# Expert weights of a mixture-of-experts stage: three transfers per expert, or one transfer of one contiguous row per partition

## The chip, the cores and the metric

The kernel runs on one core of a Trainium2 chip. The metric is the device time of one execution in microseconds (us), as the median of several runs. All data are float32.

## What is computed

The kernel computes one layer of a hybrid decoder trunk for 1024 tokens of width 1024: an adaLN modulation, a mixing part (RWKV-7 scan, stick-breaking attention, pooling), and then a mixture-of-experts feed-forward part, which is what matters here. A router chooses 6 of 64 experts for each token; the assignments are sorted by expert and padded to blocks of 128 rows, and each block goes through its expert:

```
def expert_block(args):
    tok, wts, e = args
    xb = h_pad[tok]
    yb = (jax.nn.silu(xb @ w_gate[e]) * (xb @ w_up[e])) @ w_down[e]
    return yb * wts[:, None]

y = lax.map(expert_block, (slot_tok.reshape(n_blocks, MOE_BLOCK),
                           slot_w.reshape(n_blocks, MOE_BLOCK), block_e))
return jax.ops.segment_sum(y.reshape(cap, D), slot_tok, num_segments=T + 1)[:T]
```

`w_gate[e]` and `w_up[e]` are 1024 x 256 and `w_down[e]` is 256 x 1024, so an expert has 3 matrices of 1 MiB each. With these inputs there are 80 blocks over the 64 experts: where an expert has more than 128 rows, its second block uses the weights that are already there.

## The kernel before

The program has several stages, one after the other: front, attention, RWKV, pooling, output projection with the second norm, routing, experts, final norm. The router leaves a table `btab` in SBUF with, for each block, its expert, its slot of the weight ring, and a flag "new" that is set where the block is the first of its expert.

The expert stage holds a ring of `WBUF = 4` slots: `wgu` (per partition and slot 8 x 512 floats: for each of the 8 values of k, 256 of gate and then 256 of up) and `wd` (per partition and slot 2 x 1024 floats). Every engine runs its own loop over the blocks, in rounds of four (`q` is the block number modulo 4), and waits for the others by semaphores:

- **SyncE** (SP, L1811 to L1827) reads the expert, the slot and the flag, waits until the down projection of the block that last used the slot is over (`down_done`), and issues three transfers on its queue, each under the condition "new": gate and up by L1822, down by L1825. Each adds 16 to `w_in[q]`, whether its data are moved or not. It runs three blocks ahead of TensorE.
- **GpSimd** (POOL, L1852 to L1876) does, for each block in this order: wait for rows_done, copy token numbers and weights (L1860, L1861), issue an indirect gather of 128 rows of 4 KB from `hpad` into `xb` (L1864, rows that are wanted two blocks later), copy the output row numbers (L1868), wait for VectorE's result `y`, issue an indirect scatter with addition of 128 rows of 4 KB into `accd` (L1872), and **wait until that scatter has landed** (`added`, the line after it). Only then come the next block's gather and scatter. Two scatters may hit the same row of `accd`, hence the wait.
- **TensorE** (PE, L1904 to L1936): gate and up for block b (L1915, 16 matmuls in the profile), the 8 transposes of the rows of the next block (L1883, wait for the gather's semaphore `x_in`), the down projection of the block before (L1927), and the transposes of the hidden values (L1935).
- **ScalarE** and **VectorE** do the sigmoid, the products, the copies out of PSUM, and `y` (L2004), for which VectorE waits until the scatter of the block before the last has landed (`add_done`, since `y` has two buffers).

At the start of the stage ScalarE's queue loads and stores the 8 row tiles of the residual (L1943, L1946), beside which the first weights are fetched.

Of the kernel before, what the change touches and what calls it, by code (L numbers as in the profile page):

```python
# [25 lines left out]
P = 128  # L26
# [46 lines left out]
def build(nc, ins, out, known, stop=None, dump=None):  # L73
    f = {k: v for k, v in ins.items()}
    T = f["x"].shape[1]
    D = f["x"].shape[2]
    DK = D // P
    TT = T // P
    HALF = 512
# [10 lines left out]
    NE = f["w_router"].shape[2]  # L90
    TOPK, NG, TOPG = 6, 8, 4
    EG = NE // NG
    FD = f["w_exp_gate"].shape[3]
    FK = FD // P
    NB = (T * TOPK + NE * P) // P
    RSCALE = 2.5
    WBUF = 4
# [5 lines left out]
    def sem(name):  # L103
        return top.enter_context(nc.semaphore(name))

    def at_ctx(ctx, name, shape, dt=F32):
        return ctx.enter_context(nc.sbuf_tensor(name, shape, dt))
# [66 lines left out]
    cond = at_ctx(early, "cond", [P, DK])  # L174
# [40 lines left out]
    with ExitStack() as s:  # L215
# [13 lines left out]
        @block.sync  # L229
        def _(sp):  # L230
            for i in range(TT):
                sp.dma_start(xt[i], f["x"][0][i * P:(i + 1) * P, :]).then_inc(x_in[i], 16)
            for k in range(DK):
                if k >= WA:
                    sp.wait_ge(Vn.sem, Vn.at(f"ada{k - WA}"))
                sp.dma_start(wada[k % WA][:].rearrange("p g n -> p (g n)"), w_k[:, k, 0:2 * D]).then_inc(ada_in[k % WA], 16)
            sp.wait_ge(Sn.sem, Sn.at(f"xT{TT - 1}"))
            sp.wait_ge(Vn.sem, Vn.at(f"xT{TT - 1}"))
            sp.dma_start(xTd, xT[:].rearrange("p k t -> p (k t)")).then_inc(xT_saved, 16)
            load_sb(sp, 0)  # L240
            load_late(sp, 0)
            load_late(sp, 1)
# [126 lines left out]
    with ExitStack() as s:  # L369
        names = "qkv"  # L370
        w, w_in = sbw, sbw_in
# [296 lines left out]
    with ExitStack() as s:  # L668
# [14 lines left out]
        w_in = {n: sem(f"lp_w{n}_in") for n in tiles}  # L683
# [162 lines left out]
    with ExitStack() as s:  # L846
        pc = {n: cur[:, x:x + 1] for x, n in enumerate(PRM)}
        w, w_in = rww, rw_in
# [423 lines left out]
    wr = at_ctx(mid, "wr", [P, DK, NE])  # L1272
    wg = at_ctx(mid, "ws_g", [P, DK, FD])
    wu = at_ctx(mid, "ws_u", [P, DK, FD])
    brow = at_ctx(mid, "rt_b", [P, NE])
# [161 lines left out]
    actT, wd = mixT[:, 0:FK, :], mixT[:, FK:2 * FK, :]  # L1437
    with ExitStack() as s:
# [30 lines left out]
        slot = at_ctx(s, "rt_slot", [P, TT])  # L1469
# [13 lines left out]
        w_in = rt_in  # L1483
# [269 lines left out]

    GU = 2 * FD
    wd_sh = wd
# [1 line left out]
    gfin = at_ctx(fin, "fi_gfin", [P, D])  # L1757
    g_in = sem("fi_g_in")
    with ExitStack() as s:
        wgu = at_ctx(s, "ex_wgu", [P, WBUF, DK, GU])  # L1760
        wd = at_ctx(s, "ex_wd", [P, WBUF, FK, D])
        xb = [at_ctx(s, f"ex_x{b}", [P, D]) for b in range(4)]
        xbT = [at_ctx(s, f"ex_xT{b}", [P, DK, P]) for b in range(2)]
        sig = at_ctx(s, "ex_sig", [P, FD])
        hid = at_ctx(s, "ex_hid", [P, FD])
        hidT = at_ctx(s, "ex_hidT", [P, FK, P])
# [4 lines left out]
        w_in = [sem(f"ex_w{b}_in") for b in range(4)]  # L1771
# [19 lines left out]
        gate = mixT[:, 2 * FK, :]  # L1791
# [9 lines left out]
        def n_blocks(eng):  # L1801
            return eng.value_load(btab[0:1, 3, 0:1], min_val=1, max_val=NB)

        def table(eng, row, column, top_):

            return eng.value_load(btab[0:1, column, bass.ds(row, 1)], min_val=0, max_val=top_)

        @block.sync
        def _(sp):
            n = n_blocks(sp)  # L1810
            with sp.Fori(0, ROUNDS) as i:  # L1811
                with sp.If(i * 4 <= n):
                    for q in range(4):
                        b = i * 4 + q
                        with sp.If(b < n):
                            e = table(sp, b + 1, 0, NE - 1)
                            slot = table(sp, b + 1, 1, WBUF - 1)
                            new = table(sp, b + 1, 2, 1)

                            sp.wait_ge(down_done, b * 2 + 2)  # L1820
                            for x, nm in enumerate(("w_exp_gate", "w_exp_up")):
                                sp.dma_start(wgu[:, bass.ds(slot, 1), :, x * FD:(x + 1) * FD].rearrange("p b k n -> p (b k) n"),  # L1822
                                             f[nm][0][bass.ds(e, 1)].rearrange("e (p k) n -> (e p) k n", k=DK),
                                             cond=new > 0).then_inc(w_in[q], 16)
                            sp.dma_start(wd[:, bass.ds(slot, 1), :, :].rearrange("p b k n -> p (b k n)"),  # L1825
                                         f["w_exp_down"][0][bass.ds(e, 1)].rearrange("e (p k) n -> (e p) (k n)", k=FK),
                                         cond=new > 0).then_inc(w_in[q], 16)  # L1827

            sp.dma_start(gfin[:], f["g_final"].rearrange("(a d) -> a d", a=1).to_broadcast([P, D])).then_inc(g_in, 16)
# [48 lines left out]
        @block.tensor  # L1878
        def _(pe):
            def rows_T(q):  # L1880

                for k in range(DK):
                    last = nc.tensor.transpose(bank[k // 4][:, (k % 4) * P:(k % 4 + 1) * P], xb[q][:, k::DK], ident[:])  # L1883
                return last
            n = n_blocks(pe)

            for j in range(DK):
                last = nc.tensor.matmul(bank[j // 4][:, (j % 4) * P:(j % 4 + 1) * P],
                                        mod[:, GT_F, j:j + 1].to_broadcast([P, P]), ident[:], start=True, stop=True)
            last.then_inc(gate_T, 1)  # L1890

            pe.wait_ge(rt_in["d"], 16)
            for i in range(TT):
                for h in range(2):
                    if i >= 3:
                        pe.wait_ge(sh_gated, 2 * (i - 3) + h + 1)
                    for fk in range(FK):
                        last = nc.tensor.matmul(bank[2 + 2 * (i % 3) + h][:], actT[:, fk, i * P:(i + 1) * P],
                                                wd_sh[:, fk, h * HALF:(h + 1) * HALF], start=(fk == 0), stop=(fk == FK - 1))
                    last.then_inc(sh_done[h], 1)  # L1900
            pe.wait_ge(x_in[0], 16)
            pe.wait_ge(gate_done, 2)
            rows_T(0).then_inc(first_rows, 1)
            pe.wait_ge(sh_gated, 2 * TT)  # L1904
            with pe.Fori(0, ROUNDS) as i:
                with pe.If(i * 4 <= n):
                    for q in range(4):
                        b, q3 = i * 4 + q, (q + 1) % 4
                        with pe.If(b < n):
                            slot = table(pe, b + 1, 1, WBUF - 1)  # L1910
                            pe.wait_ge(w_in[q], i * 48 + 48)
                            pe.wait_ge(xbT_v, b + 1)
                            pe.wait_ge(xbT_s, b + 1)
                            for k in range(DK):
                                last = nc.tensor.matmul(bank[2 + q % 2][:], xbT[q % 2][:, k, :],  # L1915
                                                        wgu[:, bass.ds(slot, 1), k, :].rearrange("p b n -> p (b n)"),
                                                        start=(k == 0), stop=(k == DK - 1))
                            last.then_inc(gu_done, 1)
                            pe.wait_ge(x_in[q3], i * 16 + (16 if q < 3 else 32))
                            rows_T(q3).then_inc(rows_done, 1)  # L1920
                        with pe.If(b <= n):
                            slot = table(pe, b, 1, WBUF - 1)
                            pe.wait_ge(hidT_s, b + 1)
                            for h in range(2):
                                pe.wait_ge(y_done, b * 2 + 1 + h)
                                for k in range(FK):
                                    last = nc.tensor.matmul(bank[6 + h][:], hidT[:, k, :],  # L1927
                                                            wd[:, bass.ds(slot, 1), k, h * HALF:(h + 1) * HALF]
                                                            .rearrange("p b n -> p (b n)"),
                                                            start=(k == 0), stop=(k == FK - 1))  # L1930
                                last.then_inc(down_done, 1)
                        with pe.If(b < n):
                            pe.wait_ge(hid_done, b + 2)
                            for k in range(FK):
                                last = nc.tensor.transpose(bank[4][:, k * P:(k + 1) * P], hid[:, k::FK], ident[:])  # L1935
                            last.then_inc(hidT_done, 1)  # L1936
# [144 lines left out]
```

## Time and profile before

| | us |
|---|---|
| median of 3 runs | 2385.77 |
| lowest and highest run | 2371.39, 2388.79 |
| span of the profiled execution | 2384.6 |
| TensorE busy in it | 2190.5 (92%) |
| expert loop in it, from the first L1915 at 1350.5 to the last L1927 at 2330.7 | 980.2 |

The profiled execution stands 1.2 us below the median of the runs, so its rows can be read as those of a typical run. The page's forty slices show TensorE at 9 tenths nearly throughout; the DMA engines are almost idle until the expert stage and are at 7 to 9 tenths within it. In the page's third part, the queue q1 is that of SyncE, q0 (software) is GpSimd's, and q10 is ScalarE's. A packet is what one DMA engine moves at a stretch. There are 16 DMA engines; each transfer of 128 partitions is spread over all of them, so that each gets the share of 8 partitions.

### The profile page before, as it was taken

What the parts mean: (1) busy time and instruction counts of PE and PEld (TensorE: products, weight loads), DVE (VectorE), ACT (ScalarE), POOL (GpSimd) and SP (SyncE); (2) the same over time, 40 slices, a digit from 0 to 9 for tenths busy, and PEclk for the clock granted to TensorE, in tenths of its full rate; (3) what the DMA queues carried; (4) which work ended last, traced back from release to release, by engine and by line L of the source; (5) the groups of instructions that cost most, each with busy time, mean ns of one, the idle gap of its engine ahead of it and who ended that gap; (6) DMA issues with size and microseconds to landing.
All of it is one profiled execution on the core that took longest, in us unless ns stands there. A gap on an engine that the chain in (4) does not pass through costs nothing. (4 is left out here: it accounts for less than half of the span.)

```text
span 2384.6 us, 29831 instructions
## 1 busy us (share of the span) xinstructions
PE 2190.5 (92%) x7750; PEld 1218.4 (51%) x7751; DVE 908.4 (38%) x1510; ACT 548.2 (23%) x953; POOL 475.7 (20%) x666
## 2 busy tenths in 40 slices
PE   6999999999999999989898899999999999899990
PEld 4434343358658658667545444444444444444440
DVE  7642424644644644621277422222222222122222
ACT  4242424133423423410340011111111111011112
POOL 0030303021201201200003122222222222222221
PEclk7899999979999999999999999999999999999995
DMA  9600000200100100040210978989979999999975
GB/s 379 238 1 26 0 0 0 56 1 1 29 2 1 28 2 1 1 199 0 86 73 0 344 218 259 312 258 353 332 195 337 300 319 282 292 284 346 295 204 183
DMA packets 207543, 371.70 MB, mean 156 GB/s; under 512 B 13808, under 2 KB 166768, under 8 KB 196720
## 3 DMA queue, kind: packets, MB, share of 16 engines
q1 hardware_dynamic: 180624, 276.37, 32.7%
q0 software_dynamic: 23616, 85.99, 14.7%
q10 hardware_dynamic: 3232, 8.42, 0.9%
q8 instruction: 41, 0.67, 0.1%
q14 instruction: 30, 0.25, 0.0%
HBM read 356.60 MB, written 64.49 MB: 177 GB/s over the span
## 5 line engine op out<-in xcount | busy, mean ns | idle before, releaser
L1915 PE MATMUL bank<-ex_wgu,ex_xT 128*128 x1280 | 564.5, 594 | 5.8 <-DMA ex_wd<-in_w_exp_down 5.8
L1915 PEld LDWEIGHTS bank<-ex_wgu,ex_xT 128*128 128x128 f32 x1280 | 238.3, 191 | 274.9 <-issue 274.9
L1927 PE MATMUL bank<-ex_wd,ex_hidT 128*128 x648 | 303.0, 611 | 2.1 <-DVE ex_y L2004 0.7
L1993 DVE TENSOR_TENSOR ex_sig<-ex_sig,bank 128x256 f32<-128x256 f32 x80 | 33.6, 421 | 538.4 <-ACT ex_sig L1956 538.4
L1927 PEld LDWEIGHTS bank<-ex_wd,ex_hidT 128*128 128x128 f32 x648 | 120.3, 196 | 128.9 <-issue 128.6
L1956 ACT ACTIVATE ex_sig<-bank 128x256 f32<-128x256 f32 x80 | 30.7, 384 | 518.5 <-PE bank L1915 518.5
L1860 POOL COPY ex_tok_in<-slots 128x1 int32 x80 | 14.8, 185 | 619.9 <-DMA ffn_rows<-mixed,ex_tok_out 289.7
L1883 PEld LDWEIGHTS bank<-ident,ex_x 128*128 128x128 f32 x648 | 83.7, 192 | 83.0 <-DMA ex_x<-h_rows,ex_tok_in 58.0
L1883 PE MATMUL bank<-ident,ex_x 128*128 128x128 f32 x648 | 90.0, 283 | 34.9 <-DMA ex_x<-h_rows,ex_tok_in 34.6
L1341 PE MATMUL bank<-mixed,wo 128*128 128x512 f32 x256 | 113.1, 601 | 4.8 <-DMA wo<-in_w_out 4.8
L1341 PEld LDWEIGHTS bank<-mixed,wo 128*128 128x128 f32 x256 | 80.3, 314 | 37.5 <-DMA wo<-in_w_out 5.7
L2004 DVE SCALAR_TENSOR_TENSOR mixed<-bank,ex_wt,mixed 128x512 f32<-128x512 f32 x82 | 60.8, 750 | 90.0 <-PE bank L1927 54.2
L1864 POOL DMA_INDIRECT ex_x<-h_rows,ex_tok_in x80 | 80.1, 1002 | 65.6 <-POOL ex_wt L1861 61.9
L1963 ACT ACTIVATE ex_hidT<-bank 128x256 f32<-128x256 f32 x80 | 30.7, 384 | 268.5 <-PE bank L1935 268.5
L2004 DVE SCALAR_TENSOR_TENSOR ex_y<-bank,ex_wt,mixed 128x512 f32<-128x512 f32 x80 | 59.6, 750 | 83.4 <-PE bank L1927 55.7
L585 DVE TENSOR_SCALAR sb_zc<-bank 128x128 f32<-128x128 f32 (+2 forms) x72 | 40.2, 558 | 120.8 <-PE bank L632 120.7
L471 POOL TENSOR_TENSOR sb_run<-sb_sp,ones 128x128 f32<-128x128 f32 x48 | 21.9, 456 | 297.4 <-DVE sb_sp L577 171.9
L944 POOL TENSOR_TENSOR rw_bd_k<-rw_k,rw_enL 64x512 f32<-64x512 f32 x12 | 15.2, 1264 | 325.9 <-ACT rw_eL L1132 325.4
L1872 POOL DMA_INDIRECT ffn_rows<-mixed,ex_tok_out x41 | 65.9, 1608 | 46.0 <-POOL ex_tok_out L1868 30.3
L632 PE MATMUL bank<-sb_q,sb_k 64*128 64x512 f32 (+3 forms) x144 | 71.4, 588 | 3.9 <-ACT sb_vtok L501 3.9
L641 PE MATMUL bank<-sb_sp,sb_negle 128*128 128x512 f32 (+3 forms) x144 | 72.3, 587 | 0.6 <-DVE sb_sp L577 0.6
L1872 POOL DMA_INDIRECT ffn_rows<-ex_y,ex_tok_out x40 | 64.2, 1606 | 37.6 <-POOL ex_tok_out L1868 26.7
(428 smaller groups left out, 3305.5 us busy)
## 6 DMA issues: line engine op xcount, KB each, us to landing
ex_wgu<-in_w_exp_gate SPq DMA_DIRECT2D x80, 1024.0 KB
ex_wgu<-in_w_exp_up SPq DMA_DIRECT2D x80, 1024.0 KB
ex_wd<-in_w_exp_down SPq DMA_DIRECT2D x80, 1024.0 KB
ada_late<-in_w_ada SPq DMA_DIRECT2D x8, 2048.0 KB, 7.5
wada<-in_w_ada SPq DMA_DIRECT2D x8, 1024.0 KB, 10.7
mixed<-in_x SPq DMA_DIRECT2D x8, 512.0 KB, 7.0
x_transposed<-hT SPq DMA_DIRECT2D x1, 4096.0 KB, 18.1
wo<-in_w_out SPq DMA_DIRECT2D x8, 512.0 KB, 8.0
```

Source lines behind the costliest of these rows:

```text
L585: v(nc.vector.tensor_scalar(zc[st % 2][:, lo:hi], bank[st % 4][:, lo:hi], 30.0, None, ALU.min), f"zc{st}")
L632: t(nc.tensor.matmul(bank[x % 4][:, lo:hi], a_["k"][hd, j * P:(j + 1) * P], a_["q"][hd, g * HALF + lo:g * HALF + hi], start=True, stop=Tru ...
L641: last = nc.tensor.matmul(bank[st % 4][:, lo:hi], negge[:], spl[st % 4][:, lo:hi], start=False, stop=True, skip_group_check=True)
L1341: return nc.tensor.matmul(bank[n % 4][:], wo[:, k, j::DK], mixT[:, k, h * HALF:(h + 1) * HALF], start=(k == KORDER[0]), stop=(k == KORDER[ ...
L1864: pool.indirect_dma_start(xb[q3][:], None, hpad, bass.IndirectOffsetOnAxis(ap=tok_in[q3][:], axis=0)).then_inc(x_in[q3], 16)
L1872: pool.indirect_dma_start(accd, bass.IndirectOffsetOnAxis(ap=tok_out[:], axis=0), y[q3 % 2][:], None, compute_op=ALU.add).then_inc(added, 16)
L1883: last = nc.tensor.transpose(bank[k // 4][:, (k % 4) * P:(k % 4 + 1) * P], xb[q][:, k::DK], ident[:])
L1915: last = nc.tensor.matmul(bank[2 + q % 2][:], xbT[q % 2][:, k, :], wgu[:, bass.ds(slot, 1), k, :].rearrange("p b n -> p (b n)"), start=(k ...
L1927: last = nc.tensor.matmul(bank[6 + h][:], hidT[:, k, :], wd[:, bass.ds(slot, 1), k, h * HALF:(h + 1) * HALF] .rearrange("p b n -> p (b n)" ...
L1956: nc.scalar.activation(sig[:], bank[2 + q % 2][:, 0:FD], ACT.Sigmoid).then_inc(sig_done, 1)
L1993: nc.vector.tensor_tensor(sig[:], sig[:], bank[2 + q % 2][:, 0:FD], ALU.mult).then_inc(silu_done, 1)
L2004: nc.vector.scalar_tensor_tensor(out=y[q1 % 2][:, hc], in0=bank[6 + h][:], scalar=wt[q1][:], in1=gate[:, hc], op0=ALU.mult, op1=ALU.mult)\
```

## The change

The host joins the three matrices of each expert into one array `w_experts` of shape 64 x 128 x 6144. For each partition it holds, in this order, the 8 rows of gate and up side by side (8 x 512 floats), and the 2 rows of down (2 x 1024 floats): 24 KB that lie together in HBM. `wgu` and `wd` become one ring tensor `wex` of the same total size, with the same order within a slot. SyncE issues one transfer per block under the same condition. TensorE waits for 16 instead of 48 per round and takes its operands from the joint tensor.

```diff
-        wgu = at_ctx(s, "ex_wgu", [P, WBUF, DK, GU])
-        wd = at_ctx(s, "ex_wd", [P, WBUF, FK, D])
+        wex = at_ctx(s, "ex_w", [P, WBUF, DK * GU + FK * D])
...
                             sp.wait_ge(down_done, b * 2 + 2)
-                            for x, nm in enumerate(("w_exp_gate", "w_exp_up")):
-                                sp.dma_start(wgu[:, bass.ds(slot, 1), :, x * FD:(x + 1) * FD].rearrange("p b k n -> p (b k) n"),
-                                             f[nm][0][bass.ds(e, 1)].rearrange("e (p k) n -> (e p) k n", k=DK),
-                                             cond=new > 0).then_inc(w_in[q], 16)
-                            sp.dma_start(wd[:, bass.ds(slot, 1), :, :].rearrange("p b k n -> p (b k n)"),
-                                         f["w_exp_down"][0][bass.ds(e, 1)].rearrange("e (p k) n -> (e p) (k n)", k=FK),
+                            sp.dma_start(wex[:, bass.ds(slot, 1), :].rearrange("p b n -> p (b n)"),
+                                         f["w_experts"][bass.ds(e, 1)].rearrange("e p n -> (e p) n"),
                                          cond=new > 0).then_inc(w_in[q], 16)
...
-                            pe.wait_ge(w_in[q], i * 48 + 48)
+                            pe.wait_ge(w_in[q], i * 16 + 16)
...
-                                                        wgu[:, bass.ds(slot, 1), k, :].rearrange("p b n -> p (b n)"),
+                                                        wex[:, bass.ds(slot, 1), k * GU:(k + 1) * GU]
+                                                        .rearrange("p b n -> p (b n)"),
...
-                                                            wd[:, bass.ds(slot, 1), k, h * HALF:(h + 1) * HALF]
+                                                            wex[:, bass.ds(slot, 1), DK * GU + k * D + h * HALF:DK * GU + k * D + (h + 1) * HALF]
                                                             .rearrange("p b n -> p (b n)"),
...
     arrays = {f"in_{k}": np.ascontiguousarray(v) for k, v in inputs.items() if k not in _SKIPPED}
+    gate, up, down = (arrays.pop(f"in_w_exp_{k}")[0] for k in ("gate", "up", "down"))
+    n = len(gate)
+    arrays["in_w_experts"] = np.concatenate(
+        [np.concatenate([gate.reshape(n, P, -1, gate.shape[2]), up.reshape(n, P, -1, up.shape[2])], axis=3).reshape(n, P, -1),
+         down.reshape(n, P, -1)], axis=2)
```

## Rows read from the trace of the kernel before

**Rows 1.** Page, costliest groups: busy and mean ns, then idle before and its releaser
```profile
L1915 PE MATMUL bank<-ex_wgu,ex_xT 128*128 x1280 | 564.5, 594 | 5.8 <-DMA ex_wd<-in_w_exp_down 5.8
L1883 PE MATMUL bank<-ident,ex_x 128*128 128x128 f32 x648 | 90.0, 283 | 34.9 <-DMA ex_x<-h_rows,ex_tok_in 34.6
```
**Rows 2.** Busy time by stretch: us, PE PEld DVE ACT POOL, PEclk, DMA share, GB/s
```profile
1450.00:1550.00 100.00, 100.00 (x301) 49.90 (x300) 26.47 (x45) 12.29 (x27) 25.23 (x41) 1.00 0.89 276
...
1850.00:1950.00 100.00, 95.08 (x272) 45.81 (x271) 23.76 (x40) 10.93 (x24) 24.96 (x40) 0.98 0.97 306
```
**Rows 3.** Timeline of SyncE's queue: start, us, issue; two blocks that load weights
```profile
1421.26 0.63 SPq L1822 DMA_DIRECT2D ex_wgu<-in_w_exp_gate  x1
...
1422.87 1.39 SPq L1825 DMA_DIRECT2D ex_wd<-in_w_exp_down  x1
1432.68 0.60 SPq L1822 DMA_DIRECT2D ex_wgu<-in_w_exp_gate  x1
```
**Rows 4.** Who waited for whom, whole span: us in total, times, longest us
```profile
POOL ex_tok_in L1860 <- DMA ffn_rows<-mixed,ex_tok_out: 289.7, 40, 10.1
POOL ex_tok_in L1860 <- DMA ffn_rows<-ex_y,ex_tok_out: 288.8, 38, 10.6
...
PEld bank L1883 <- DMA ex_x<-h_rows,ex_tok_in: 58.0, 30, 5.3
```
**Rows 5.** Timeline of POOL: first and last of 80 block starts
```profile
1352.62 0.18 POOL L1860 COPY ex_tok_in<-slots 128x1 int32 x1 [33.93 <-DMA ffn_rows<-hT]
...
2331.70 0.19 POOL L1860 COPY ex_tok_in<-slots 128x1 int32 x1 [5.25 <-DMA ffn_rows<-mixed,ex_tok_out]
```
**Rows 6.** Timeline of POOL: one block beside a weight load, and the next start
```profile
1421.69 1.00 POOL L1864 DMA_INDIRECT ex_x<-h_rows,ex_tok_in  x1 [0.79 <-POOL ex_wt L1861]
...
1423.78 1.60 POOL L1872 DMA_INDIRECT ffn_rows<-ex_y,ex_tok_out  x1 [0.89 <-POOL ex_tok_out L1868]
1433.19 0.19 POOL L1860 COPY ex_tok_in<-slots 128x1 int32 x1 [7.81 <-DMA ffn_rows<-ex_y,ex_tok_out]
```
**Rows 7.** Timeline of POOL: two starts at the end, when no weights are loaded
```profile
2311.66 0.18 POOL L1860 COPY ex_tok_in<-slots 128x1 int32 x1 [5.23 <-DMA ffn_rows<-mixed,ex_tok_out]
...
2321.64 0.18 POOL L1860 COPY ex_tok_in<-slots 128x1 int32 x1 [5.17 <-DMA ffn_rows<-ex_y,ex_tok_out]
```
**Rows 8.** DMA 1505.4:1508.2, gate and up alone: packets, MB, share of 16 engines
```profile
q1 hardware_dynamic: 987, 1.00, 109.4%
```
**Rows 9.** DMA 1502.8:1503.9, down alone
```profile
q1 hardware_dynamic: 60, 0.48, 103.6%
```
**Rows 10.** DMA 1051.8:1055.8, the load with 32 KB rows of an earlier stage
```profile
q1 hardware_dynamic: 49, 1.61, 92.9%
```
**Rows 11.** DMA 1496.4:1497.9, a gather beside gate and up
```profile
q0 software_dynamic: 112, 0.46, 79.8%
```
**Rows 12.** DMA 1511.6:1514.1, a scatter beside gate and up
```profile
q0 software_dynamic: 109, 0.45, 89.1%
q1 hardware_dynamic: 110, 0.12, 17.0%
```
**Rows 13.** DMA 1524.8:1528.3, a scatter beside down
```profile
q0 software_dynamic: 104, 0.39, 56.2%
q1 hardware_dynamic: 128, 0.68, 49.1%
```
**Rows 14.** Timeline of POOL: the start that waited for the scatter of rows 13
```profile
1530.27 0.18 POOL L1860 COPY ex_tok_in<-slots 128x1 int32 x1 [9.72 <-DMA ffn_rows<-ex_y,ex_tok_out]
```
**Rows 15.** DMA 1422.7:1425.8, right after the gather of rows 6 was issued
```profile
q1 hardware_dynamic: 854, 0.87, 97.0%
```
**Rows 16.** Timeline of PE: a late gather and the matmuls behind it
```profile
1902.10 1.17 PE L1883 MATMUL bank<-ident,ex_x 128*128 128x128 f32 x8 [2.57 <-DMA ex_x<-h_rows,ex_tok_in]
1903.31 5.39 PE L1927 MATMUL bank<-ex_wd,ex_hidT 128*128 x8
...
1916.52 3.60 PE L1927 MATMUL bank<-ex_wd,ex_hidT 128*128 x8
```

More of the change, by code:

```diff
@@ L92, in build @@
     EG = NE // NG
-    FD = f["w_exp_gate"].shape[3]
+    FD = f["w_sh_gate"].shape[2]
     FK = FD // P
```

## The prediction

> **What bounds the kernel now.** I read the page first. TensorE is busy 92% of the span, and the dearest group is the gate and up matmuls of the expert stage; it hardly ever waits for weights: 5.8 us, once. Its transposes of gathered rows do wait [rows 1]. Then the busy time by stretch: early in the expert loop TensorE is busy for 100 us of 100, later for 95 of 100, and there the DMA engines are at 0.97 [rows 2]. So two things are near their limit together, and the question is which of them the change touches.
>
> TensorE's own period is read from SyncE's queue, which follows the down projections: 1432.68 - 1421.26 = 11.42 us per block [rows 3]. The loop has 81 passes (80 blocks and one more for the last down projection), and 81 x 11.42 = 925 us. It takes 980.2, so 55 us are waits, nearly all for gathered rows [rows 1, 4]. They are what can be won at most.
>
> Who makes the rows late is seen in GpSimd's queue. Its waits for landed scatters are the largest in the stage, 578 us [rows 4]. From its first to its last block start there are 79 periods in 979.1 us: 12.4 each, more than TensorE's 11.42 [rows 5]. One of its periods is serial: about 4.8 us from the block's start to the end of the scatter's issue (1420.59 to 1423.78 + 1.60, the start being 1.1 before the gather's issue), and then the wait for the scatter, 7.8 us beside a weight load [rows 6], and 5.2 where no weights move (period 2321.64 - 2311.66 = 9.98) [rows 7]. **So the stage is bound by the latency of the scatter, and this depends on what the weight queue puts between its packets.** TensorE sits just below it.
>
> **The change part by part.**
>
> *SyncE.* Two of three issues per block go: some 1.2 us of its queue. SyncE waits for TensorE between blocks anyway [rows 3]: 0.
>
> *TensorE.* Same matmuls, same bytes per operand, the wait for 16 instead of 48 of the same kind: 0.
>
> *DMA work.* An engine's share of one expert is 8 partitions: now 128 packets of 1 KB (gate, up) and 8 of 8 KB (down). A 1 KB packet takes 2.8 us x 16 x 1.094 / 987 = 0.050 us [rows 8], an 8 KB one 1.1 x 16 x 1.036 / 60 = 0.304 [rows 9]. An expert costs 128 x 0.050 + 8 x 0.304 = 8.8 us. Does a 24 KB row go as one packet? An earlier load with 32 KB rows does: 1.61 MB in 49 packets, each 4.0 x 16 x 0.929 / 49 = 1.213 us [rows 10]. I take 24/32 of it, 0.91 us, and 8 x 0.91 = 7.3 us per expert: 1.5 us less. A gather's packet costs 1.5 x 16 x 0.798 / 112 = 0.17 us [rows 11], a scatter's 0.33 (below); 8 of each are 4.0 us. The sum for a block with weights falls from 12.8 to 11.3, just below TensorE's 11.42. Taken alone this would set TensorE free.
>
> The Trainium skill ("DMA: Bandwidth & Descriptors", "Rules for kernel authors") says to join many small transfers into a large one. The trace agrees as to the bytes: 0.050 us for 1 KB is 20 GB/s per engine, 0.304 for 8 KB is 27. By the rule alone the change would come out as rival B.
>
> *How the two queues share an engine.* A scatter that met gate and up: 109 packets of its own and 110 of SyncE's in the same 2.5 us [rows 12]. One that met down: 104 against 128, some of these the tiny ones that count a semaphore up [rows 13]. So the engines take one packet from each queue in turn, of whatever size. The scatter's packet costs 2.5 x 16 x 0.891 / 109 = 0.33 us, and what lies between two of them is one packet of weights: 0.05 us now, 0.30 in the down part, 0.91 after the change. The scatter beside down spread over 3.5 us against 2.5, and the wait behind it was 9.7 us instead of 7.8 [rows 13, 14, 6].
>
> The same page ("Queues, rings and completion order") has the engine drain a whole packet, "≈9-17 descriptors typical", before it switches. If one of these packets were a recorded one the two agree. If 1 KB rows were grouped so, one turn of the weights would be 9 to 17 KB now already; the equal counts [rows 12] speak against that. By it a scatter would wait little more than now, as in rival C.
>
> *The new collisions.* Per expert an engine has 8 weight packets of 0.91 us, and each that falls between packets of a gather or a scatter moves GpSimd's chain by 0.91: 0 to 7.3 us per block. Without collisions the period is the present one less the 1 KB packets between the 16 of gather and scatter, 12.6 - 16 x 0.05 = 11.8. (I keep the rest of the present surplus over 9.98, for a queue that starts late beside a busy one: after the gather's issue, 854 packets of SyncE passed and none of GpSimd's in 3.1 us [rows 15].)
>
> *How many collide.* In a period near 12 us, GpSimd has packets under way for 4.0 us, in two pieces 1 to 2 us apart, and a free gap of about 6.6 us from the end of the scatter to the next gather's first packet (5.4 us after the block start: 1.1 to its issue, 1.0 of it, and 3.3, a little more than [rows 15] show). Weights that begin with the gap collide once (7.3 - 6.6). Begun at its end, they all do. Where they begin is set: SyncE issues at the end of a down projection, and where TensorE waits for rows, this is 1.2 + 3.7 us after they landed [rows 16]. With about 1.2 us to land and 1.2 to 4 until the weights' first packet, they start 7.3 to 10 us after the gather's last packet, that is 2 to 5 us after the next block start. From 2.2 on: 3.5 packets alone, 4.5 beside the gather, whose end is 5.4 + 1.4 + 4.1 = 10.9, then scatter 2.6 and 1.2 to land: 14.7. From 3.5 on: 2.1 alone, 5.9 with collisions, 5.4 + 1.4 + 5.4 + 3.8 = 16.0. The phase the loop locks into is a bad one. I take the middle, 15.3 (3.8 collisions).
>
> *Sum.* 64 blocks bring new weights, at 15.3; 15 of the 79 periods do not, at 10.0: 64 x 15.3 + 15 x 10.0 = 1129 us against 979, so +150. On the profiled execution, 2384.6 + 150 = 2534.6; with the 1.2 by which the runs' median stands above it, 2536, rounded: **2535 us.** Two to six collisions (13.6 to 17.3 per block) give 2426 to 2663; I give 2420 to 2660 as this case's own range.
>
> *Start.* The first weights gain about 1.5 us of the 5.8 [rows 1], while the residual's 4 KB rows meet 0.91 us packets instead of 0.05: 24 turns, up to some 7 us beyond what now ends before. Between -5 and +7; I take 0.
>
> *TensorE's clock.* After a wait of 2.57 us the down projection took 5.39 us instead of 3.60 at 1916 [rows 16]. With waits of 3 to 4 us in every block TensorE may need 13 to 14 us for a block. This is hidden while GpSimd's period is 15; if that were 12, it would be the bound and cost 1.8 x 64 = 115 us.
>
> **The rivals.**
>
> *A, the large packets stretch the scatter (the forecast), 2420 to 2660.* For it: the equal counts and the longer wait [rows 12 to 14]. Chance 0.64.
>
> *B, faster: the relieved engines clear the chain.* If the weights lock into the gap, or a 24 KB row is served in smaller turns, the 1.5 us of DMA work per expert come back: GpSimd's period on average falls below 11.42, TensorE is the bound, and the stage takes 925 us: 2385 - 55 = 2330; with half of it 2358. It decides as soon as fewer than about 0.5 packets collide per block with weights (64 x 11.8 + 15 x 10 = 905 us; 0.3 x 64 more reach 925, 1 more each 963). For it: the packet times [rows 8 to 10]; against: the wait beside down [rows 13, 14]. Chance 0.17.
>
> *C, no change within 1%:* about one collision per block eats the gain, 963 us (one) to 1000 (1.6), 2368 to 2405. Chance 0.10.
>
> *D, all eight collide,* or a queue that starts late waits for all packets taken ahead (some 53 small ones per engine [rows 15]; of large ones it could be all 8): 11.8 + 7.3 = 19.1, 64 x 19.1 + 150 = 1372: 2780. Chance 0.09.
>
> That the change does not do what it says (rows cut into 4 KB or less) is part of B; the 32 KB packets speak against it [rows 10].
>
> **How the numbers follow.** The time is A's, 2535. The range leaves out the best part of B (0.11) and D (0.08): 2350 to 2665. Within 1% is about what a measurement of this kernel can tell from no change. Faster is B, 0.17; same is C, 0.10; slower is A and D, 0.73.
>
> **What would show each step.** Packets: q1 with 8192 packets of 24 KB for the weights, its share of the engines down by 64 x 1.5 / 2385 = 4 points. Sharing: equal counts of q0 and q1 in a window of a scatter, and GpSimd's wait for the scatter up from 7.8 to 10 or 11 us, its total from 578 to some 730. Bound: waits of PE's L1883 for the gather from 34.6 us [rows 1] to over 100. The period of blocks without weights stays at 10. If the waits for scatters fall instead, A is wrong at the sharing; if they rise and the time does not, at the bound.

## The result

| | before | after |
|---|---|---|
| median us | 2385 | 2484 (4 runs, 2454 to 2519) |
| span of the profiled execution | 2384.6 | 2451.7 |
| GpSimd's first to last block start, 79 periods | 979.1 | 1037.2 |
| mean period of GpSimd's chain | 12.39 | 13.13 |

The kernel became slower: ratio 1.032, 95% interval 1.026 to 1.037. Ratios, here and below, leave out runs more than 1.5% above the fastest of the same kernel (here two of four, and seven of the eleven of three_8k below), while medians and ranges take all. Taken again beside other kernels, the changed kernel gave 2498 us (2488 to 2507) and a ratio of 1.045 (1.038 to 1.052). The profiled execution is the fastest of all eight of these, so its rows show less than the usual loss: the profiled execution of the second time has a span of 2505.5 us, and its 79 periods take 1089.3 us, 13.79 each.

The page of the changed kernel, the span and the two queues:

```profile
span 2451.7 us, 29291 instructions
...
q1 hardware_dynamic: 47504, 276.36, 28.9%
q0 software_dynamic: 23616, 85.99, 15.4%
...
L1878 PE MATMUL bank<-ident,ex_x 128*128 128x128 f32 x648 | 97.1, 299 | 87.5 <-DMA ex_x<-h_rows,ex_tok_in 87.5
```

The weights' queue moves the same bytes in 47504 packets instead of 180624 and takes 28.9% of the engines' time instead of 32.7%. The spans differ; in time it is 0.289 x 2451.7 = 709 us instead of 0.327 x 2384.6 = 780, 71 us less. So the transfer did become cheaper. But the transposes of gathered rows waited 87.5 us, against 34.6 in [rows 1].

Who waited for whom (us in total, times, longest us), beside [rows 4]:

```profile
POOL ex_tok_in L1855 <- DMA ffn_rows<-mixed,ex_tok_out: 334.0, 39, 15.4
POOL ex_tok_in L1855 <- DMA ffn_rows<-ex_y,ex_tok_out: 297.2, 38, 14.4
...
PEld bank L1878 <- DMA ex_x<-h_rows,ex_tok_in: 99.9, 15, 8.6
```

GpSimd's wait for its scatters grew from 578 to 631 us, and the longest from 10.1 to 15.4. GpSimd's timeline shows how. First a stretch near the start of the loop, then one near its end:

```profile
1488.35 0.18 POOL L1855 COPY ex_tok_in<-slots 128x1 int32 x1 [5.36 <-DMA ffn_rows<-ex_y,ex_tok_out]
1500.61 0.19 POOL L1855 COPY ex_tok_in<-slots 128x1 int32 x1 [7.46 <-DMA ffn_rows<-mixed,ex_tok_out]
1513.14 0.18 POOL L1855 COPY ex_tok_in<-slots 128x1 int32 x1 [7.73 <-DMA ffn_rows<-ex_y,ex_tok_out]
...
2182.29 0.18 POOL L1855 COPY ex_tok_in<-slots 128x1 int32 x1 [13.90 <-DMA ffn_rows<-mixed,ex_tok_out]
2194.64 0.18 POOL L1855 COPY ex_tok_in<-slots 128x1 int32 x1 [7.56 <-DMA ffn_rows<-ex_y,ex_tok_out]
2213.99 0.18 POOL L1855 COPY ex_tok_in<-slots 128x1 int32 x1 [14.53 <-DMA ffn_rows<-mixed,ex_tok_out]
2226.83 0.18 POOL L1855 COPY ex_tok_in<-slots 128x1 int32 x1 [8.04 <-DMA ffn_rows<-ex_y,ex_tok_out]
```

Early, the periods are 12.3 and 12.5 us as before the change. Late, they alternate: 12.4, 19.4, 12.8. In the waits of 14 us the rows of GpSimd met the large packets. The DMA view of the changed kernel at 2203.5:2209, inside the wait of 14.53 us (packets, MB, share of 16 engines), is the counterpart of [rows 12, 13]:

```profile
q1 hardware_dynamic: 67, 1.65, 74.7%
q0 software_dynamic: 65, 0.27, 25.3%
```

65 packets of the scatter and 67 of the weights, in turn. But a weight packet is 1.65 MB / 67 = 24.6 KB and takes 5.5 x 16 x 0.747 / 67 = 0.98 us, so three quarters of the window go to the weights. From the first row of that block's gather to the last of its scatter (2197.4:2213.1) the view is:

```profile
q1 hardware_dynamic: 173, 3.86, 67.8%
q0 software_dynamic: 288, 1.05, 29.2%
```

3.86 MB / 24.6 KB is 157 weight packets, nearly ten per engine: a whole expert and part of the next went between the rows of one block. Counted in the same way from the packets of the trace, 14 of 77 blocks had 7.5 or more weight packets per engine between their rows, with a mean period of 18.3 us, and 57 had at most 2.5, with a mean of 11.5. Periods of 17 us and more: 13 of 79 here, 20 of 79 in the second profiled execution, and one before the change, the first (19.8).

The busy time by stretch (us, PE PEld DVE ACT POOL, PEclk, DMA share, GB/s) shows the two regimes as TensorE sees them:

```profile
1421.00:1621.00 200.00, 200.00 (x599) 99.76 (x598) 51.98 (x89) 24.19 (x53) 56.11 (x90) 1.00 0.85 277
1622.00:1755.00 133.00, 107.92 (x301) 54.14 (x300) 25.72 (x44) 12.29 (x27) 24.96 (x40) 0.90 0.85 283
2137.00:2292.00 155.00, 125.19 (x339) 61.80 (x339) 29.43 (x50) 13.65 (x30) 30.16 (x49) 0.88 0.78 254
```

For 200 us TensorE has no idle time: here the change costs nothing. In the other two stretches it is idle for a fifth of the time and its granted clock is 0.90 and 0.88 on average, and the DMA engines too are less busy (0.85 and 0.78) than the 0.89 and 0.97 of [rows 2]: neither of these is at its limit. That a chain of latencies is the limit is what the experiments test.

Where the 67.1 us between the profiled executions lie: the stages before are 2.6 us shorter in this execution (the matmuls of the shared expert start at 1313.57 instead of 1316.17); from there to GpSimd's first block it takes 49.2 us instead of 36.5, +12.8; the loop's 79 periods +58.1; what follows them -1.2.

### The profile page after: what moved, and what is told of

Read it like the earlier page. It is cut to its first block and busy times, and to the rows that moved or that the text cites. A ratio compares the mean times of both kernels' runs of the same rounds, so it can differ in the third digit from the quotient of the medians.

```text
span 2451.7 us, 29291 instructions
## 1 busy us (share of the span) xinstructions
PE 2202.1 (90%) x7750; PEld 1230.6 (50%) x7751; DVE 907.0 (37%) x1510; ACT 548.1 (22%) x953; POOL 475.9 (19%) x666
## 3 DMA queue, kind: packets, MB, share of 16 engines
q1 hardware_dynamic: 47504, 276.36, 28.9%
q0 software_dynamic: 23616, 85.99, 15.4%
## 5 line engine op out<-in xcount | busy, mean ns | idle before, releaser
L1910 PE MATMUL bank<-ex_w,ex_xT 128*128 x1280 | 565.2, 594 | 15.0 <-ACT ex_xT L1944 15.0
L1910 PEld LDWEIGHTS bank<-ex_w,ex_xT 128*128 128x128 f32 x1280 | 238.5, 191 | 284.5 <-issue 284.5
L1923 PE MATMUL bank<-ex_w,ex_hidT 128*128 x648 | 313.6, 629 | 1.7 <-issue 1.0
L1923 PEld LDWEIGHTS bank<-ex_w,ex_hidT 128*128 128x128 f32 x648 | 126.2, 206 | 132.4 <-issue 132.4
L1878 PE MATMUL bank<-ident,ex_x 128*128 128x128 f32 x648 | 97.1, 299 | 87.5 <-DMA ex_x<-h_rows,ex_tok_in 87.5
L1878 PEld LDWEIGHTS bank<-ident,ex_x 128*128 128x128 f32 x648 | 91.1, 195 | 131.6 <-DMA ex_x<-h_rows,ex_tok_in 99.9
L1993 DVE COPY ex_xT<-bank 128x512 f32<-128x512 f32 x80 | 54.7, 684 | 96.0 <-PE bank L1878 96.0
L1954 ACT ACTIVATE ex_xT<-bank 128x512 f32<-128x512 f32 x80 | 47.8, 597 | 142.2 <-PE bank L1878 142.2
```

Source lines behind the costliest of these rows:

```text
L1923: last = nc.tensor.matmul(bank[6 + h][:], hidT[:, k, :], wex[:, bass.ds(slot, 1), DK * GU + k * D + h * HALF:DK * GU + k * D + (h + 1) * HALF]
L1954: nc.scalar.activation(xbT[q3 % 2][:, 4:8, :].rearrange("p k t -> p (k t)"), bank[1][:], ACT.Copy).then_inc(xbT_s, 1)
L1993: nc.vector.tensor_copy(xbT[q3 % 2][:, 0:4, :].rearrange("p k t -> p (k t)"), bank[0][:])\
```

## The experiments

Theory A is that of the prediction: the engines take packets from the queues in turn, so a packet of a gather or scatter waits for one packet of weights however large it is, and GpSimd's serial chain (gather issue, scatter issue, landing) carries this into the time. Its rivals are T (it is the single transfer with its single semaphore), F (gather and scatter are slow of themselves, or something else grew), G (a 24 KB packet harms in any phase, since the engines are nearly full), H (the engines' total work or TensorE's clock is the bound) and S (the start of the stage). Each median stands beside runs of the kernel before on the same chip, whose medians were 2379 to 2385.

### Packet size and number of transfers

To vary the packet alone, the ring tensor was laid out so that a row cannot be joined: a piece of each of the four slots side by side. TensorE's operands are taken from the new places; everything else is as in the changed kernel.

```diff
-        wex = at_ctx(s, "ex_w", [P, WBUF, DK * GU + FK * D])
+        wex = at_ctx(s, "ex_w", [P, CN, WBUF, CH])   # CH floats per piece, CN pieces per slot
...
-                            sp.dma_start(wex[:, bass.ds(slot, 1), :].rearrange("p b n -> p (b n)"),
-                                         f["w_experts"][bass.ds(e, 1)].rearrange("e p n -> (e p) n"),
+                            sp.dma_start(wex[:, :, bass.ds(slot, 1), :].rearrange("p c b n -> p (c b) n"),
+                                         f["w_experts"][bass.ds(e, 1)].rearrange("e p (c n) -> (e p) c n", n=CH),
```

8 KB pieces (CH = 2048):

> One transfer per expert as in the changed kernel, but its 24 KB per partition land as three pieces of 8 KB (the ring tensor holds a piece of all four slots side by side, so that the rows cannot be joined). Theory A (each packet of a gather or scatter waits for one packet of weights, whatever its size): packets of 0.30 us instead of 0.91, at most 16 x 0.30 = 4.9 us per block, more evenly spread: below the changed kernel, 2390 to 2450. Rival T (it is the single transfer, its one semaphore or its issue, not the packet): 2454 to 2484 as the changed kernel. Rival B' (the relieved engines would win if packets are not too large): below 2385.

4 KB (CH = 1024):

> One transfer with pieces of 4 KB. Theory A: packets of about 0.16 us, at most 16 x 0.16 = 2.6 us per block in collisions, and 48 x 0.16 = 7.7 us per expert of engine time against 8.8 before the change: 2350 to 2400. Rival T: 2454 to 2484.

2 KB (CH = 512):

> One transfer with pieces of 2 KB. Theory A: packets of about 0.084 us, at most 16 x 0.084 = 1.3 us per block, 96 x 0.084 = 8.1 us of engine time per expert: 2345 to 2385, the lowest or equal to 4 KB. Rival T: 2454 to 2484.

1 KB (CH = 256):

> One transfer with pieces of 1 KB for all of the weights, the down matrix too. Theory A: a packet is as long as a gate or up packet before the change, so the single transfer gives what the three gave: 192 x 0.050 = 9.6 us of engine time against 8.8 before, and no 0.30 us packets: 2385 to 2430. Rival T (a single transfer costs of itself): 2450 or more.

Three transfers of rows of 8 KB, contiguous on both sides:

```diff
-                            sp.dma_start(wex[:, bass.ds(slot, 1), :].rearrange("p b n -> p (b n)"),
...
+                            for x in range(3):
+                                sp.dma_start(wex[:, bass.ds(slot, 1), x * 2048:(x + 1) * 2048].rearrange("p b n -> p (b n)"),
...
-                            pe.wait_ge(w_in[q], i * 16 + 16)
+                            pe.wait_ge(w_in[q], i * 48 + 48)
```

> Three transfers per expert again, each of 8 KB rows that are contiguous in HBM and in SBUF, from the joint array and into the joint ring. Theory A: as the single transfer with 8 KB pieces, within 15 us. Rival T: as before the change, 2385, since there are three transfers again.

And the changed kernel again:

> The changed kernel once more, beside the others on one chip: 2450 to 2520, its spread from run to run a few times that of the kernel before.

Measured (q1 is the weights' queue; its share is that of the profiled execution):

| kernel | transfers | packet | median us | range | ratio, 95% | q1 share |
|---|---|---|---|---|---|---|
| one_1k | 1 | 1 KB | 2374 | 2352 to 2388 | 0.995 (0.991 to 0.999) | 34.9% |
| before | 3 | 1 KB, 8 KB | 2385 | 2368 to 2399 | | 32.7% |
| one_2k | 1 | 2 KB | 2387 | 2366 to 2394 | 0.999 (0.995 to 1.003) | 31.8% |
| one_4k | 1 | 4 KB | 2347 | 2304 to 2371 | 0.970 (0.957 to 0.982) | 30.5% |
| one_8k | 1 | 8 KB | 2447 | 2396 to 2480 | none given | 29.7% |
| three_8k | 3 | 8 KB | 2452 | 2385 to 2488 | 1.003 (0.996 to 1.010) | 29.3% |
| after_again | 1 | 24 KB | 2498 | 2488 to 2507 | 1.045 (1.038 to 1.052) | 28.4% |

The single transfer is not to blame: with pieces of 1, 2 or 4 KB it is as good as the three or better, and with 8 KB one transfer and three give the same, 2447 and 2452. T has fallen. From 4 KB up the median rises with the packet, as A says. The two kernels with 8 KB spread over 84 and 103 us from run to run, so their medians are loose; that this is the loop falling into a good or a bad phase is argued, not shown. The changed kernel taken again spread over only 19 us, where a spread several times that of the kernel before (31 us) had been expected.

The 4 KB kernel has four runs, of which two (2369, 2371) lie among those of 1 and 2 KB and two (2304, 2324) below them all. Its median is the lowest, but its lead is not firm.

The expectations missed in two places (4 KB, at 2347, lies 3 us below its range). 1 KB should have been 2385 or more, and was 2374. 2 KB should have been equal to 4 KB or better, and its median is 40 us higher. In time (share x span) q1 takes 824 us with 1 KB, 761 with 2, 722 with 4, and 711 to 728 from 8 KB up. So there may be two costs that run against each other, engine time with small packets and waiting with large ones, and by the medians 4 KB lies at the lowest point of the sizes tried. That engine time is what holds the 2 KB kernel back is argued from this column, not shown.

### Without loads

```diff
-                                         cond=new > 0).then_inc(w_in[q], 16)
+                                         cond=new * 2 > i).then_inc(w_in[q], 16)
```

> The changed kernel, but only the blocks of the first two rounds of four fetch weights; later blocks compute with what lies in the ring (their results are not the reference's). It shows the stage without contention. Theory A (GpSimd's chain is slow only because weight packets stand between its own): GpSimd's period where it is bound by itself is 10.0 us, less than TensorE's 11.42, so the loop is TensorE's: 81 x 11.42 = 925 us and the whole 2330 to 2345. Rival F (gather and scatter are slow of themselves, or something else grew in the changed kernel): 2385 or more.

This kernel leaves out the loads of all but the first eight blocks; the later ones compute with what lies in the ring. 2321 us (2316 to 2322), ratio 0.976 (0.972 to 0.979), a little below the range given. Who GpSimd waited for in it, us in total, times, longest:

```profile
POOL ex_tok_in L1855 <- PE bank L1878: 328.2, 63, 5.7
POOL ex_tok_in L1855 <- DMA ffn_rows<-ex_y,ex_tok_out: 64.4, 10, 11.7
...
POOL ex_tok_in L1855 <- DMA ffn_rows<-mixed,ex_tok_out: 31.2, 6, 5.5
```

The same gathers and scatters, but now GpSimd waits for TensorE (328 us) and for its scatters 96 us instead of 631. Its 79 periods take 906.4 us, 11.47 each: TensorE's pace. All of the contention between the weights and GpSimd's rows is thus worth 163 to 177 us in the changed kernel (2484 or 2498 less 2321) and about 60 before. F has fallen.

### The chain: scatter first

If the serial chain is what carries the loss, the loss must shrink when the gather leaves it, though packets and loads stay as they are.

```diff
                         b, q3 = i * 4 + q, (q + 3) % 4
+                        with pool.If(b <= n):
+                            ... (row numbers, wait for y, scatter: moved up)
                         with pool.If(b < n):
                             ... (token numbers, gather: as before)
-                        with pool.If(b <= n):
-                            ... (row numbers, wait for y, scatter)
+                        with pool.If(b <= n):
                             pool.wait_ge(added, b * 16 + 16)
```

> The changed kernel with its 24 KB packets, but GpSimd issues a block's scatter first and the gather behind it, and then waits for the scatter. The gather's issue, its late start and its collisions thus leave the serial chain. Theory A (this chain bounds the stage): from block start to scatter issue 2.8 us, 3.4 until its first packet beside weights, 2.6 of its own, 1.2 to land, 10.0 us per block and 0.91 for each weight packet between the scatter's own: with two to three of them about 12.3, so 2330 to 2400. Rival H (the engines' total work or TensorE's clock bounds the changed kernel): 2450 to 2500, no gain.

2352 us (2343 to 2354), ratio 0.984 (0.978 to 0.991), with 24 KB packets. Changing the order of two issues took 130 to 145 us off the changed kernel and put it below the kernel before. GpSimd's timeline, one block and the start of the next:

```profile
1991.39 0.18 POOL L1853 COPY ex_tok_out<-slots 128x1 int32 x1 [6.43 <-DMA ffn_rows<-mixed,ex_tok_out]
1992.46 1.60 POOL L1857 DMA_INDIRECT ffn_rows<-ex_y,ex_tok_out  x1 [0.89 <-POOL ex_tok_out L1853]
...
1995.16 1.00 POOL L1868 DMA_INDIRECT ex_x<-h_rows,ex_tok_in  x1 [0.79 <-POOL ex_wt L1865]
2003.34 0.18 POOL L1853 COPY ex_tok_out<-slots 128x1 int32 x1 [7.18 <-DMA ffn_rows<-ex_y,ex_tok_out]
```

The scatter is issued 1.1 us after the block's start instead of about 3.2, and the gather's issue lies within its landing. The period here is 11.95 us, on average (2301.57 - 1367.53) / 79 = 11.82. H has fallen: with the same packets and loads the time is 2352, so neither the engines' work nor TensorE's clock of itself kept the changed kernel at 2484. The phase is not held fixed here. One of 80 periods is 17 us or longer, against 13 and 20 of 79, so the edit shortened the chain and also removed the blocks that met a whole expert; what each is worth is not separated.

### The phase: a later issue

```diff
-                            sp.wait_ge(down_done, b * 2 + 2)
+                            sp.wait_ge(rows_done, b + 2)
```

> The changed kernel with its 24 KB packets, but SyncE issues block b's weights after TensorE's transposes in pass b-2 instead of after its down projection in pass b-3: some 7 us later in the period. Where TensorE waits for gathered rows, the weights then start at the tail of the scatter and mostly fall into GpSimd's free gap. Theory A with the phase as the deciding part: two or fewer collisions per block, 2350 to 2430. Rival G (a 24 KB packet harms in any phase, since the engines are nearly full): 2454 to 2520 as the changed kernel.

2470 us (2458 to 2479), ratio 1.038 (1.033 to 1.043): hardly better than the changed kernel, and above the range given. The number is the one that G gave. G's reason, that such a packet harms in any phase, does not fit the 2352 us of the scatter-first kernel with the same packets. Its timeline says that the phase did change:

```profile
1863.85 0.18 POOL L1855 COPY ex_tok_in<-slots 128x1 int32 x1 [9.96 <-DMA ffn_rows<-ex_y,ex_tok_out]
1877.42 0.18 POOL L1855 COPY ex_tok_in<-slots 128x1 int32 x1 [7.88 <-DMA ffn_rows<-mixed,ex_tok_out]
1892.04 0.18 POOL L1855 COPY ex_tok_in<-slots 128x1 int32 x1 [9.82 <-DMA ffn_rows<-ex_y,ex_tok_out]
1906.00 0.18 POOL L1855 COPY ex_tok_in<-slots 128x1 int32 x1 [9.15 <-DMA ffn_rows<-mixed,ex_tok_out]
```

Instead of 12.4 and 19.4 in turn there are now steady periods of 13.6, 14.6, 14.0: the worst collisions have gone, and so have the stretches without any. The mean is no better, 13.57. The packets of the traces show why. Blocks with 7.5 or more weight packets per engine between their rows are down to 1 of 77, from 14. But a gather that was issued while weights were under way had its first row only about 3.3 us after the issue ended, instead of 0.7 us with idle engines, and this now happened in 59 of 76 blocks, against 39 in the changed kernel. Twenty blocks more at 2.6 us are some 50 us, which takes back much of what the collisions gave. So which blocks collide can be steered, but this way of placing the weights does not clear the chain. A better place was not tried.

With 4 KB pieces and the same edit:

> One transfer in pieces of 4 KB and the later issue together. Theory A: small packets leave little for the phase to win: 2330 to 2365, at or below the 2347 of the 4 KB pieces alone. If the shorter lead of the weights hurts, TensorE waits for them and it is above 2370.

2329 us (2311 to 2345), ratio 0.979 (0.973 to 0.985), 8 us above the kernel without loads. Its lead over one_4k alone, 2347 (2304 to 2371), is within their ranges, so that the phase helps here isn't shown.

### The start

```diff
             n = n_blocks(sp)
+            for x in x1_in:
+                sp.wait_ge(x, 16)
             with sp.Fori(0, ROUNDS) as i:
```

> The changed kernel, but SyncE waits until the residual's eight row tiles have landed before it fetches the first weights. In the changed kernel VectorE waited 16.5 us for these tiles and GpSimd's loop began 10 us later than before. Theory S (the start is a part of the loss of its own): 5 to 12 us less than the changed kernel, 2440 to 2475. Rival: no difference, since the first weights then come later and TensorE waits for them instead.

2489 us (2430 to 2510): no gain is seen, though a range of 80 us could hide the 5 to 12 that S gave, and the trace has to decide. In the changed kernel VectorE's sums waited for the residual's rows, which meet the 24 KB packets (first listing, 16.5 us in three waits), and TensorE's first expert matmul came 43.5 us after the shared expert's first one (1313.57 to 1357.07), against 34.3 before. With the wait it came after 31.2 (second listing):

```profile
1330.77 1.23 DVE L1980 TENSOR_TENSOR hT<-hT,mixed 128x1024 f32<-128x1024 f32 x1 [2.57 <-DMA hT<-x_rows]
...
1340.59 1.23 DVE L1980 TENSOR_TENSOR hT<-hT,mixed 128x1024 f32<-128x1024 f32 x1 [7.40 <-DMA hT<-x_rows]
...
1349.53 1.23 DVE L1980 TENSOR_TENSOR hT<-hT,mixed 128x1024 f32<-128x1024 f32 x1 [6.52 <-DMA hT<-x_rows]
```

```profile
1312.79 27.63 PE L1895 MATMUL bank<-mixed 128*128 128x512 f32 x64
...
1344.00 8.75 PE L1912 MATMUL bank<-ex_w,ex_xT 128*128 x16 [2.69 <-DMA ex_w<-in_w_experts]
```

TensorE started 12 us earlier and nothing came of it, since GpSimd's loop, which bounds the stage, still began at 1362.74 (1362.82 in the changed kernel). It waits until the sums of the residual are stored (47.40 us of waiting, 46.70 in the changed kernel), and these stores now ran beside the weights as the loads had before. That it was these stores is argued; what the trace shows is that GpSimd's loop began no earlier. The rival gave the time rightly and the reason wrongly, since TensorE did not wait longer for its weights.

### Both remedies together

4 KB pieces and the scatter first:

> Pieces of 4 KB and the scatter first. Theory A: both causes are gone, TensorE is the bound as without loads: 2310 to 2335. Rival: 2347 as with 4 KB pieces alone.

**2305 us (2303 to 2309), ratio 0.965 (0.960 to 0.971)**, the best of all and 3.5% below the kernel before. The page's groups and a stretch of its busy time:

```profile
L1919 PE MATMUL bank<-ex_w,ex_xT 128*128 x1280 | 564.4, 594 | 2.4 <-ACT ex_xT L1951 2.4
...
L1887 PE MATMUL bank<-ident,ex_x 128*128 128x128 f32 x648 | 84.9, 274 | 0.0
```

```profile
2100.00:2240.00 140.00, 140.00 (x416) 69.52 (x415) 35.33 (x60) 16.38 (x36) 39.82 (x64) 1.00 0.95 322
```

The transposes wait for no gather any more, and TensorE has no idle time and the full clock. From GpSimd's first block to the last it takes (2260.42 - 1358.56) / 79 = 11.42 us each, TensorE's own period. It came out 5 us below the range given, and 16 below the kernel without loads, which has the gather first.

## Why the prediction was right, and where it was off

**The bound** was named rightly. GpSimd's chain carries the time, and TensorE is just below it: shown by the scatter-first kernel (2352 with the very same packets) and by the one without loads.

**The DMA work** fell by less than worked out: 71 us of engine time, 1.1 us per expert, for 1.5 us per expert or 96 us. The page's shares, 32.7% and 28.9%, are of spans of different length; 71 us are 3.0 points of the old span, for the 4 forecast. The reason is the packet: over the whole loop one of 24 KB took 0.98 us on average, not 0.91.

**The sharing** held: counts of 65 and 67 in a common window. The Trainium skill ("DMA: Bandwidth & Descriptors", "Rules for kernel authors") says to join many small transfers into a large one. The traces agree as to the engines' time and disagree as to the kernel's: in pieces of 4 KB the median was 1.5% below that of the kernel before, though two of its four runs (2369, 2371) lay at that kernel's fastest (2370), and joining to 24 KB lost 4 to 5%.

**The number of collisions** is the term that was mis-sized. The prediction took 3.8 per block with weights and a period of 15.3, hence +150 us; the loop grew by 58 in the profiled execution. With 10.0 us for the 15 periods without new weights, the 64 others took (1037.2 - 150) / 64 = 13.9 us, which is 2.3 collisions of 0.91 us. In the second profiled execution they took (1089.3 - 150) / 64 = 14.7 us, 3.2 collisions, so the mean that was forecast is nearer to a usual run than to the fastest one. The step that failed is "the phase the loop locks into is a bad one": it does not lock. The 3.8 stand for no kind of block that is common. Most blocks met at most 2.5 packets (mean period 11.5 us) and some met all eight or more (18.3 us), close to the 19.1 that rival D gave to every block; after such a block the next is fast (19.4, then 12.8), and for 200 us the loop stayed at TensorE's pace. So the size of the loss rests on how often a slow block comes, 13 or 20 times in 79, and this the prediction had no means to give; that its 15.3 stood near the mean of a mixture is in part luck. The later issue did settle into one phase, at 13.6 to 14.6 us, between the 11.8 worked out without collisions and the 15.3.

**The limit for rival B** was given as fewer than about 0.5 packets per block; its own sum (0.3 us x 64) makes it a third of a packet of 0.91 us. Nothing else hangs on it.

**The start** was taken at 0 within -5 and +7; GpSimd's loop began 12.8 us later in its stage. The delay was seen (24 turns of 0.91 us) but taken as hidden for the most part. It was not for GpSimd, whose loop waits for the last store.

**The waits** forecast at 730 us for scatters were 631, and TensorE's for gathered rows 87.5 where over 100 was named. In the second profiled execution they were 694 and 119. Both go with the number of collisions. **The clock** did fall, to 0.90 and 0.88 in the slow stretches: a down projection took 5.26 us behind a wait of 7.81, and 3.60 without one:

```profile
2205.35 3.60 PE L1923 MATMUL bank<-ex_w,ex_hidT 128*128 x8
...
2223.86 1.97 PE L1878 MATMUL bank<-ident,ex_x 128*128 128x128 f32 x8 [7.81 <-DMA ex_x<-h_rows,ex_tok_in]
2225.62 5.26 PE L1923 MATMUL bank<-ex_w,ex_hidT 128*128 x8
```

That this was hidden behind GpSimd's chain, as the prediction had it, agrees with the scatter-first kernel, but was not tried by itself.

## What to carry to other kernels

A bulk transfer that is itself hidden is not free to take any shape: its packet size is the time that every packet of a latency-bound transfer beside it has to wait. Where such a transfer (here a gather and a scatter that must land before the next) is on the path, choose the bulk rows no longer than a few KB (4 KB was the best median here), and look at what stands ahead of it in its own serial chain: from the changed kernel, reversing the order of two issues took off as much (2352 us) as cutting the packets to 4 KB (2347), and the two together 179 to 193 us (2305). Judge a coalesced load by the waits of the other queues, not by its own bytes per second.

## What the runs showed of the hardware

**A queue that starts beside a busy one starts late by a number of bytes, not of packets.** The first windows behind the issue of a gather, with weight packets of 24 KB (changed kernel, 2216.1:2218.9) and of 4 KB (one_4k, 1819:1820.9), hold no packet of GpSimd's, like the 854 of 1 KB in 3.1 us in [rows 15]:

```profile
q1 hardware_dynamic: 47, 1.16, 98.2%
```

```profile
q1 hardware_dynamic: 193, 0.79, 103.1%
```

Per engine these are 3 packets, 12 and 53. Over all gathers of an execution that met a busy queue (counted from the packets of the traces), the first row came at the median 3.7 us after the issue's end with 1 KB packets, 3.4 with 2 KB, 3.2 with 4 KB, 3.1 with 8 KB and 3.2 with 24 KB, and about 80 KB of weights per engine had passed each time: 79 packets of 1 KB, 20 of 4 KB, 3 to 4 of 24 KB. With no weights under way it came after 0.7 us. So rival D's reason (all packets taken ahead go first, whatever their size) does not hold: the lead did not become 8 large packets, 7.3 us. Why it is 80 KB stays open.

**The time from run to run** may depend on how the two queues happen to meet: it spread over 7 us in one_4k_swap and 5 us without loads, over 84 and 103 us with 8 KB packets. No run tried this by itself.
